# A Conformer convolution module re-laid with tokens in four phases on the partitions, without barriers between layers

## What was changed

The module is laid out anew. The gate's output of one chunk is written in phase order (token = 4 u + q) and copied by SyncE's DMAs (16 for a chunk, 128 in all) into a layout with 4 phases x 32 channels on the partitions. A group of 32 channels then needs nine banded 128 x 128 matrices instead of 31 diagonal ones for 128 channels: 32 groups x 9 products of 512 columns stand in place of 32 x 31. VectorE builds the nine matrices of a group in one instruction from a table that the host lays out. The sums for the layer norm are accumulated on TensorE with a block matrix of ones, two products behind each group, while the taps of later groups run. Then the normalisation runs group by group for all 2048 tokens at once, SiLU follows, and 128 more DMAs bring the result back to channels on partitions before the second product starts. The root is taken by Ln and Exp instead of Sqrt and a reciprocal. The second product's bias is added to x ahead of time, its residual is one VectorE operation for half a block, and the MLP's norm is computed in its tail. The five barriers are gone; the first product, the MLP and the attention's projections wait for the token blocks of h as they get ready, and the attention's K and V projections take another order.

The diff, cut to its core (sizes of tables, semaphore names and the removed barrier calls are left out):

```diff
-        zp = scr[:, 0:9152].bitcast(BF16).rearrange("p (c s w) -> p c s w", c=8, s=8)
+        tw = [scr[:, 576 * i:576 * i + 576].bitcast(BF16)[:, 0:1152].rearrange("p (s n) -> p s n", s=9) for i in range(4)]
+        dwtab = scr[:, 2304:3456].rearrange("p (g n) -> p g n", g=32)
+        ybf = [scr[:, 3488 + 256 * i:3744 + 256 * i].bitcast(BF16) for i in range(2)]
+        ysq = [scr[:, 4000 + 256 * i:4256 + 256 * i].bitcast(BF16) for i in range(2)]
+        zsrc = [scr[:, 8192 + 1152 * i:9344 + 1152 * i].bitcast(BF16) for i in range(2)]
+        zph = [scr[:, o:o + 1152].bitcast(BF16).rearrange("p (q s w) -> p q s w", q=4, s=8)
+               for o in [10496 + 1152 * c for c in range(5)] + [4512 + 1152 * c for c in range(3)]]
+        sg = [scr[:, 16384 + 512 * i:16896 + 512 * i] for i in range(2)]
+        cmean, crstd = scr[:, 16384:16896], scr[:, 16896:17408]
+        zst = [scr[:, 17408 + 256 * i:17664 + 256 * i].bitcast(BF16) for i in range(4)]
+        bones = scr[:, 18432:18496].bitcast(BF16)
+        zsT = [scr[:, 1024 * c:1024 * c + 1024].bitcast(BF16).rearrange("p (q n) -> p q n", q=4) for c in range(8)]
         hflat = h[:].rearrange("p c n -> p (c n)")
-        sg = [scr[:, 17344:17344 + 512], scr[:, 17856:17856 + 512]]
-        zcb = scr[:, 0:2048].bitcast(BF16).rearrange("p (c n) -> p c n", c=8)
-        sqz = scr[:, 2048:4096].bitcast(BF16).rearrange("p (c n) -> p c n", c=8)
-        cmean = scr[:, 4096:4608]
-        crstd = scr[:, 4608:5120]
-        ct1 = [scr[:, 5120:5632], scr[:, 5632:6144]]
-        ctmp2 = [scr[:, 6144:6656], scr[:, 6656:7168]]
-
-        def zc(c):
-            if c < 4:
-                return hflat[:, c * 4096:(c + 1) * 4096].bitcast(F32)
-            return scr[:, 9152 + (c - 4) * 2048:9152 + (c - 3) * 2048]
-
-        def zs(c):
-            if c < 4:
-                return hflat[:, c * 4096:c * 4096 + 2048]
-            return scr[:, 9152 + (c - 4) * 2048:9152 + (c - 4) * 2048 + 1024].bitcast(BF16)
+
+        def yf(g):
+
+            if g < 16:
+                return hflat[:, 1024 * g:1024 * g + 1024].bitcast(F32)
+            return scr[:, 8192 + 512 * (g - 16):8704 + 512 * (g - 16)]
 
...
@@ -396,25 +397,21 @@
 
         sqs = [scr[:, 2048 * i:2048 * i + 2048].bitcast(BF16).rearrange("p (c n) -> p c n", c=8) for i in range(2)]
 
+
+        KV = [(0, 0), (0, 1), (0, 2), (1, 0), (1, 1), (1, 2), (0, 3), (1, 3)]
+
+        def h_out(r, tb, c):
+
+            dst = h[:, c, tb * TB:(tb + 1) * TB]
+            return dst.rearrange("p (s q u) -> p s u q", s=2, q=4) if r == 2 else dst
+
+        def h_in(r, tmp):
+            return tmp.rearrange("p (s u q) -> p s u q", s=2, q=4) if r == 2 else tmp
+
         def sq_dst(r, tb, c):
             if r == 5:
                 return sqs[tb % 2][:, c, :]
             return h[:, c, tb * TB:(tb + 1) * TB]
-
-
-        bars = {}
-        for l in range(LAYERS):
-            if l % 3:
-                bars[l, 'norm1'] = len(bars) + 1
-            if l % 3 == 1:
-                bars[l, 'glu'] = len(bars) + 1
-                bars[l, 'dw'] = len(bars) + 1
-            if l == 1:
-                bars[l, 'mix'] = len(bars) + 1
-
-        def barrier(e, w, l, name):
-            e.drain().then_inc(s_bar, 1)
-            w.wait_ge(s_bar, 3 * bars[l, name])
 
 
         def tensor_program(pe):
...
@@ -543,59 +540,62 @@
                 stats(r, NTB - 1)
 
             def conf(l):
+                r1, r = 2 * l, 2 * l + 1
                 for c in range(NCH):
                     g, cc = c // 2, c % 2
                     w1 = wtile(('pw1', 0, g))[:, 0:4096].rearrange("p (k n) -> p k n", k=8)
                     w.wait_ge(*tile_ready(TILE_AT['pw1', 0, g]))
                     for tb in range(NTB):
                         i = c * 4 + tb
-                        bv, bg = (2 * i) % 8, (2 * i + 1) % 8
+                        h_ready(r1, tb)
                         if i >= 4:
-                            w.wait_ge(s_zp, ((i - 4) // 4) * 8 + (i - 4) % 4 + 1)
-                            w.wait_ge(s_sg, i - 4 + 1)
+                            w.wait_ge(s_zp, (i - 4) // 4 * 12 + 2 * ((i - 4) % 4) + 2)
+                            w.wait_ge(s_sg, i - 3)
+                        elif i == 3:
+
+                            w.wait_ge(s_ln, r1 * NTB + 4)
+                            w.wait_ge(s_mod, mod_base(l) + 4)
+                        for gate in range(2):
+                            for k in range(NCH):
+                                mm = pe.matmul(ps[:, (2 * i + gate) % 8, :],
+                                               w1[:, k, 256 * gate + cc * 128:256 * gate + (cc + 1) * 128],
+                                               h[:, k, tb * TB:(tb + 1) * TB], start=(k == 0), stop=(k == NCH - 1))
+                            mm.then_inc(s_pw1, 1)
+                w.wait_ge(s_zp, 7 * 12 + 8)
+                w.wait_ge(s_cini, 5)
+                for g in range(34):
+                    if g < 32:
+                        c = g // 4
+                        w.wait_ge(s_zf[c % 2], 256 * (c // 2 + 1))
+                        w.wait_ge(s_tw, g + 1)
+                        if g >= 4:
+                            w.wait_ge(s_ysq, g - 3)
+                        for s in range(9):
+                            mm = pe.matmul(ps[:, g % 4, :], tw[g % 4][:, s, :], zph[c][:, g % 4, :, s:s + 64],
+                                           start=(s == 0), stop=(s == 8))
+                        mm.then_inc(s_dw, 1)
+                    if g >= 2:
+                        n = g - 2
+                        w.wait_ge(s_ybf, n + 1)
+                        w.wait_ge(s_ysq, n + 1)
+                        pe.matmul(ps[:, 4, :], bones, ybf[n % 2], start=(n == 0), stop=(n == 31))
+                        pe.matmul(ps[:, 5, :], bones, ysq[n % 2], start=(n == 0), stop=(n == 31)).then_inc(s_cst, 1)
+                w2 = [wtile(('pw2', 0, i))[:, 0:4096].rearrange("p (k n) -> p k n", k=8) for i in range(2)]
+                for i in range(4):
+                    w.wait_ge(s_zb[i], 64 * 8)
+                for tb in range(NTB):
+                    for oc in range(NCH):
+                        v = tb * NCH + oc
+                        w.wait_ge(*tile_ready(TILE_AT['pw2', 0, oc // 4]))
+                        if v >= 4:
+                            w.wait_ge(s_cres, 2 * (v - 3))
                         for k in range(NCH):
-                            mm = pe.matmul(ps[:, bv, :], w1[:, k, cc * 128:(cc + 1) * 128],
-                                           h[:, k, tb * TB:(tb + 1) * TB], start=(k == 0), stop=(k == NCH - 1))
-                        mm.then_inc(s_pw1, 1)
-                        for k in range(NCH):
-                            mm = pe.matmul(ps[:, bg, :], w1[:, k, 256 + cc * 128:256 + (cc + 1) * 128],
-                                           h[:, k, tb * TB:(tb + 1) * TB], start=(k == 0), stop=(k == NCH - 1))
-                        mm.then_inc(s_pw1, 1)
-                barrier(pe, w, l, 'glu')
-                for c in range(NCH):
-                    dg = wtile(('diag', 0, c))[:, 0:31 * 128].rearrange("p (k n) -> p k n", k=31)
-                    w.wait_ge(s_dg, (c + 1) * 31)
-                    for tb in range(NTB):
-                        i = c * 4 + tb
-                        if i >= 8:
-                            w.wait_ge(s_zc, i - 8 + 1)
-                        for k in range(31):
-                            mm = pe.matmul(ps[:, i % 8, :], dg[:, k, :], zp[:, c, 2 * tb:2 * tb + 2, k:k + 256],
-                                           start=(k == 0), stop=(k == 30))
-                        mm.then_inc(s_dw, 1)
-                barrier(pe, w, l, 'dw')
-                for tb in range(NTB):
-                    for half, src in ((0, zcb), (1, sqz)):
-                        w.wait_ge(s_zst, (tb + 1) * 16)
-                        for c in range(NCH):
-                            mm = pe.matmul(ps[:, 2 * tb + half, :], ones[:], src[:, c, :],
-                                           start=(c == 0), stop=(c == NCH - 1))
-                        mm.then_inc(s_cst, 1)
-                for hf in range(2):
-                    w2 = wtile(('pw2', 0, hf))[:, 0:4096].rearrange("p (k n) -> p k n", k=8)
-                    w.wait_ge(*tile_ready(TILE_AT['pw2', 0, hf]))
-                    for tb in range(NTB):
-                        w.wait_ge(s_zs, (tb + 1) * 8)
-                        for o4 in range(4):
-                            i = (hf * 4 + tb) * 4 + o4
-                            if i >= 8:
-                                w.wait_ge(s_ctm, i - 8 + 1)
-                            else:
-                                w.wait_ge(s_cln, (i // 2) * 4 + 3)
-                            for k in range(NCH):
-                                mm = pe.matmul(ps[:, i % 8, :], w2[:, k, o4 * 128:(o4 + 1) * 128],
-                                               zs(k)[:, tb * TB:(tb + 1) * TB], start=(k == 0), stop=(k == NCH - 1))
```

(253 more changed lines are left out.)

87 lines of the change are left out of this document (26 added, 61 removed).

## What the kernel has to compute

```python
def _conformer_conv(h, w_pw1, b_pw1, dw_w, dw_b, ln_g, ln_b, w_pw2, b_pw2):
    val, gate = jnp.split(h @ w_pw1 + b_pw1, 2, axis=-1)     # 1024 -> 2 x 1024
    z = val * jax.nn.sigmoid(gate)
    z = _dwconv_centred(z, dw_w, dw_b)                       # depthwise, 31 taps
    z = jax.nn.silu(_layernorm(z, ln_g, ln_b))               # over 1024 channels
    return z @ w_pw2 + b_pw2

# per layer i (kind = i % 3)
h = _modulate(x, sh1, sc1)          # RMSNorm, scale, shift
y = mixer(h)
x = x + g1 * y
h = _modulate(x, sh2, sc2)
x = x + g2 * jnp.square(jax.nn.relu(h @ w_ff1)) @ w_ff2
```

## Where the time went without the edit

| | |
|---|---|
| Time, median of 3 runs (lowest to highest) | 4026.47 us (4016.05 to 4096.77) |
| Profiled execution: time, span of the slowest core | 3998.08 us, 3996.5 us |
| Spans of the eight cores | 3982.1 to 3996.5 us |
| Mean granted TensorE clock of the cores | 0.923 to 0.932 |
| PE, DVE, ACT, POOL busy | 82%, 50%, 39%, 4% of the span |

### One profiled run, no edit

One profiled execution on the slowest core, in us unless ns is written; L12 is line 12 of the kernel. 1 busy time (PEld: TensorE's weight loads), 2 busy tenths in 40 slices (PEclk: granted clock), 3 DMA queues, 4 the chain that ended last, 5 costly groups with the idle time before them and its releaser, 6 DMA issues.

```text
span 3996.5 us, 46993 instructions; the slowest of 8 cores (3982.1 to 3996.5 us)
## 1 busy us (share of the span) xinstructions
PE 3286.4 (82%) x16786; PEld 1523.5 (38%) x17088; DVE 1993.3 (50%) x2741; ACT 1563.4 (39%) x1965; POOL 174.9 (4%) x217
## 2 busy tenths in 40 slices
PE   1566699999899638999978888899999556699998
PEld 0222244444344213444434444344444122244443
DVE  2678654445341157444464444454446677654445
ACT  2677641114210344111246666531114668541113
POOL 1000000000000000000010000000001000000000
PEclk8787799999999768999989999899999778899999
DMA  9150445521100204443242433155534211412222
GB/s 193 20 67 11 116 64 85 85 43 22 22 1 11 32 0 64 66 72 53 38 73 63 81 80 75 49 72 76 85 43 98 29 22 17 111 27 37 43 43 85
DMA packets 219171, 227.04 MB, mean 57 GB/s; under 512 B 34496, under 2 KB 178496, under 8 KB 218432
## 3 DMA queue, kind: packets, MB, share of 16 engines
q0 software_dynamic: 173392, 157.30, 27.7%
q1 hardware_dynamic: 45552, 66.71, 5.3%
HBM read 343.92 MB, written 37.36 MB: 95 GB/s over the span
## 4 chain that ended last, share of the span: by engine, by line
PE 72%; DVE 10%; ACT 9%; issue 6%; DMA 3%; DVEq 0%; ACTq 0%; SPq 0%; POOLq 0%
PE ps L732 22%; PE ps L717 21%; PE ps L573 5%; DVE scr L1092 3%; PE ps L477 3%; PE ps L491 3%; PE ps L538 3%; PE ps L645 2%; PE ps L616 2%; PE ps L660 2%; PE ps L557 1%; DMA scr<-w_mod 1%; DVE ps L1265 1%; PE ps L693 1%; PE ps L561 1%
## 5 line engine op out<-in xcount | busy, mean ns | idle before, releaser
L717 PE MATMUL ps<-h,wr 128*128 128x512 bf16 x3998 | 898.2, 383 | 32.4 <-ACT scr L993 22.5
L732 PE MATMUL ps<-scr,wr 128*128 128x512 bf16 x4011 | 883.8, 379 | 4.5
L993 ACT ACTIVATE scr<-ps 128x512 f32<-128x512 f32 x512 | 304.4, 596 | 1246.7 <-PE ps L717 1241.6
L1358 DVE TENSOR_TENSOR scr<-scr 128x512 bf16<-128x512 f32 x512 | 354.0, 692 | 550.8 <-ACT scr L993 550.7
L1366 DVE SCALAR_TENSOR_TENSOR xT<-ps,mod,xT 128x512 f32<-128x512 f32 x512 | 384.3, 751 | 454.8 <-PE ps L732 454.7
L717 PEld LDWEIGHTS ps<-h,wr 128*128 128x128 bf16 x4096 | 401.1, 99 | 514.9 <-issue 47.6
L732 PEld LDWEIGHTS ps<-scr,wr 128*128 128x128 bf16 x4096 | 400.1, 98 | 481.2
L477 PE MATMUL ps<-scr,wr 128*128 128x512 bf16 x494 | 171.7, 505 | 255.0 <-ACT xT L832 129.7
L781 ACT ACTIVATE h<-xT 128x512 bf16<-128x512 f32 x256 | 156.8, 626 | 273.4 <-DVE xT L1366 128.3
L573 PE MATMUL ps<-scr,wr 128*128 128x512 bf16 x992 | 217.7, 381 | 8.8 <-DVE wr L1195 8.8
L942 ACT ACTIVATE scr<-ps 128x1024 bf16<-128x1024 f32 (+1 forms) x160 | 153.8, 982 | 168.3 <-DVE ps L1265 124.7
(11 more groups left out here) (125 smaller groups left out, 3099.3 us busy)
## 6 DMA issues: line engine op xcount, KB each, us to landing
wr<-w_ff POOLq DMA_DIRECT2D x64, 1024.0 KB, 12.4
scr<-w_mod POOLq DMA_DIRECT2D x48, 1024.0 KB, 21.4
xT<-xin SPq DMA_DIRECT2D x4, 2048.0 KB, 33.5
wr<-lru_w_in POOLq DMA_DIRECT2D x16, 512.0 KB, 24.1
k_out<-scr SPq DMA_DIRECT2D x32, 256.0 KB, 5.2
v_out<-scr SPq DMA_DIRECT2D x32, 256.0 KB, 2.3
x_scr<-xT SPq DMA_DIRECT2D x4, 2048.0 KB, 10.7
y_out<-scr SPq DMA_DIRECT2D x32, 256.0 KB, 2.1
```

The source lines that it names most:

```text
L717: mm = pe.matmul(ps[:, (v - 1) % 3, :], w1[c // 4][:, k, (c % 4) * 128:(c % 4 + 1) * 128], h[:, k, tb * TB:(tb + 1) * TB], start=(k == 0), ...
L732: mm = pe.matmul(ps[:, 3 + (v - 1) % 3, :], w2[k // 4][:, k % 4, oc * 128:(oc + 1) * 128], hid[:, k, tb * TB:(tb + 1) * TB], start=(k == 0 ...
L993: act.activation(out=rl[(v - 1) % 3], in_=ps[:, (v - 1) % 3, :], func=AF.Relu).then_inc(s_relu, 1)
L1358: dve.tensor_tensor(out=hid[:, c, tb * TB:(tb + 1) * TB], in0=q, in1=q, op=ALU.mult).then_inc(s_hid, 1)
```

## A guess before measuring

TensorE's products were taken to set the end, except at the layer norm. A 635 us stretch summed to 384 us, 251 less; with 10 us ahead of attention and 23 us taken off, 238 us gained: 3788 us, range 3740 to 3860.

## Measured

Faster: a run takes 4.9% less time than it did.

| | before | after |
|---|---|---|
| Median of all runs, us (lowest to highest) | 4055.41 (4016.05 to 4096.77) | 3831.99 (3812.22 to 3901.74) |
| Ratio, least disturbed executions | | 0.9513, 95% interval 0.9423 to 0.9603 |
| Least span of any core in any execution, us | 3982.1 | 3779.7 |
| Span of core 5 in the profiled execution, us | 3987.4 | 3782.1 |

The change made the kernel 4.9% faster, which is some 196 us of the 4026 us that stood ahead of the prediction. In many executions one die has a lower granted clock than the other and the slowest core takes tens of microseconds or more longer; the ratio leaves out the executions in which this was marked, so it is not the quotient of the two medians, and stages are compared on core 5, the least disturbed core of the two profiles taken together (granted clock 0.928 and 0.929).

A forecast was written before the change was run, and what follows sets the result against it.

The forecast's parts named there:

- the main term: Convolution taps on TensorE: 704 of 992 products of 512 columns removed, at 0.219 us for one product.
- the copies behind the norm: Copies out of the layer norm: 0.33 us issue each, four to a group, 1.3 us, just inside VectorE's 1.4 us.
- the seam ahead of the module: Between layer 0's MLP and the first tap product: 5 us of gap, then 512 first-matrix products in 112 us.
- the allowance for what had no price: 23 us taken off the gain for slower TensorE clock after the norm, VectorE's residual tail and late DMAs.
- The forecast for the taps with the statistics among them: Convolution stage on TensorE: 288 tap and 64 statistics products in 77 us.
- The reading of the norm before: Kernel before, from the taps' end at 1352 us to the second product's start at 1492 us: 140 us, mostly norm.
- The MLP's norm: Second product with statistics 63 us, seam 8 us, MLP's first 256 products with modulation's small ones about 62 us.
- the wait ahead of attention: Ahead of attention: removing the wait may give 10 us.
- The slower ending: Small copies at 1.9 us one after another: 128 hold the norm 243 us, time about 4110 us; chance of slower 0.02.

## Looking back

### Why the prediction held in the main, and was 44 us too low

The prediction was 3788 us with 3740 to 3860 us as its range; the kernel took 3832 us. The direction and the main term held. Two terms of the sum did not, the copies behind the norm and the seam ahead of the module, and the allowance for what had no price was too small.

Two measures are used below, since the slowest core's time spreads by as much as most of the effects: the stages on core 5, the least disturbed core of the profiles, and the least span of any core in any execution.

**The main cause of the outcome.** The gain is TensorE time: the module's convolution takes 288 products of 512 columns instead of 992. With the 704 products put back (the nine matrices of a group used over and over) and all else of the change kept, the stage from the first to the last tap product went from 78.4 to 233.3 us and the least span of any core from 3779.7 to 3932.6 us. That is 153 of the 202 us by which the change shortened the same measure (3982.1 to 3779.7 us). The forecast for the taps with the statistics among them was 77 us, the measurement 78.4 us. TensorE was full there in both kernels, 217.36 us busy of 218 before and 77.64 of 79 after, so removed products came off the end one for one.

**The rest of the gain.** The five barriers are 25 us: with them put back the least span was 3805.0 us. The norm's stage, from the end of the taps to the start of the second product, became 32.3 us shorter, while its 64 statistics products moved among the taps and cost 15.6 us there (the 154.9 us that the 704 products cost, less the 139.3 us that the stage gained). The stretch from the second product to the MLP's second layer became 24.5 us shorter, of which the barriers account for 4.6 us. What the hidden statistics and the MLP's norm in the tail are worth is read from these stages alone; no run put either back.

**The copies behind the norm, the step that failed.** The sum said that SyncE issues a copy in 0.33 us, four for a group in 1.3 us, just inside the 1.4 us that VectorE needs for a group's normalisation. The 0.33 us came from a single store of 128 rows to device memory. The 128 copies of 32 rows within SBUF took 0.575 us each to issue and 0.62 us each with the gaps between them, 79.4 us in all on core 5 and 2.5 us for a group. So SyncE set the pace, and until the last copy had landed TensorE idled for 87.1 us, where the sum had 57 us. With one copy of 128 rows for a group instead of four of 32 (which leaves out the regrouping of phases and channels, at the same rows and bytes), one issue took 0.465 us, the idle stretch was 51.8 us and the least span 31 us shorter. So the number of instructions was the limit, not rows or bytes. The page "DMA: Bandwidth & Descriptors" of the Trainium skill, section "Measured (HBM→SBUF, 128 partitions, SWDGE, issued from GpSimd)", calls transfers under 64 KB descriptor-dominated. That is for loads from HBM that GpSimd issues, and no run here tried those; the copies here were of 32 KB within SBUF, issued from SyncE, and their cost went by the number of instructions at the same number of rows.

The 128 copies into the new layout, ahead of the taps, cost almost nothing: SyncE's queue spent 106.7 us on them beside the first product, and TensorE waited 2.3 us before the first tap product.

**The seam ahead of the module.** The sum had 117 us from the end of layer 0's MLP to the first tap product (5 us of gap and 512 products); it took 132.7 us. The change writes h in phase order, 2-byte elements 128 bytes apart. ScalarE's write of 128 x 512 then took 2.80 us instead of 0.81 us and VectorE's 1.58 us instead of 0.57 us, in the tail where both engines work for the next norm, so that TensorE began on three blocks and then stood for 9.7 us. With h in token order and the phase step moved to the reads behind the first product, the same stretch took 118.2 us. The diff showed the rearranged view, and the sum had no term for what its writes cost. The page "SBUF — State Buffer" of the Trainium skill, section "Door 1: The DMA port swizzle", says that accesses in one 16-byte line run at full bandwidth and that each step to a new line pays. The trace agrees that such a step pays, 2.80 against 0.81 us for the same elements; it does not test where the line ends.

**The reading of the norm before.** The prediction took 140 us from the end of the taps to the start of the second product. That was the start of a late piece of the chain; the second product's first instructions came 119.4 us after the taps. The statistics that the change hides were 24 us of that. What TensorE waited for there, 95.1 us, shrank by only 8 us. The stretch was summed term by term, so this misreading did not enter the time, but it made the norm look like a larger gain than it was.

**The MLP's norm and the wait ahead of attention.** From the second product to the MLP's second layer the sum had 133 us and the kernel took 137.5 us. Ahead of attention 10 us were forecast and 8.4 us measured.

**The allowance.** 23 us had been set aside for late DMAs, the clock and the residual, and that was about half of what was wanted. The stretch from layer 0's MLP to the second layer of layer 1's MLP was summed to 384 us and took 435.7 us on core 5. Of these 52 us the copies are 30, the seam with its scattered writes 16, the second product's tail with the MLP's head 4.5, and the taps 1.4. The first two causes are each shown by a run, which took back 35 us and 14.5 us; that they add up to the gap is only a sum, as no run had both mended. The 52 us less the 23 us, with the 1.6 us missed ahead of attention, are 30 of the 44 us by which the forecast was too low. The other 14 us lie outside these stages or between core 5 and the slowest core, and no run shows their cause.

**The slower ending.** The prediction's rival of about 4110 us had the copies at 1.9 us each, one behind the other, 243 us for 128. They land 1.9 us after their issue, but overlap, and the issue alone, 0.62 us each, sets the rate.

### What to carry to other kernels

Where an engine is full in a stage, work taken from it comes off the end at its full price, and that term can be trusted; the errors sit in the work that the change adds. Price many small DMAs by a row of the same kind, between the same memories and many in a row, not by a lone store to another memory, and count instructions before bytes. Look at every new access pattern of a write: a rearranged view in a diff can cost several times the contiguous instruction, and a strided read in a place with slack may be much cheaper.

### What the runs showed of the hardware that was not expected

- SyncE issued 128 DMAs from SBUF to SBUF, each with 32 rows of 1 KB, in 79.4 us, 0.62 us each, of which the issue was 0.575 us. A copy within SBUF of 128 rows of 1 KB took 0.465 us to issue, a 128 KB store of as many rows to device memory 0.34 us (medians). The same bytes in 32 DMAs of 128 rows shortened TensorE's idle stretch by 35 us.
- Writing 512 2-byte elements in each partition with 128 bytes between neighbours took ScalarE 2.80 us instead of 0.81 us and VectorE 1.58 us instead of 0.57 us.
- Reading 256 4-byte elements from PSUM and 256 from SBUF with 16 bytes between neighbours took VectorE 0.664 us instead of 0.479 us, far less than the scattered write.
- In the 87 us without products the granted clock was 0.51, the lower level of 1.2 GHz. In the 137 us that followed it was 0.95, and TensorE was busy for 125.75 us of them; by that the lower clock behind the idle stretch cost some 7 us at most (an estimate, 5% of 137 us).
